# High parts of weight units written interleaved by element, and experts' second products on even and odd tokens

## The chip, the cores and the metric

One core of one Trainium2 chip runs the whole program once. The metric is the device time in microseconds (us) of that execution. TensorE (PE) multiplies, VectorE (DVE) and ScalarE (ACT) work on elements, GpSimd (POOL) does a little, SyncE (SP) issues the DMAs that bring weights from memory.

## The reference, cut to what matters

Two transformer-like blocks work on 256 tokens of width 1024, all in float32. The first block has two layers. Each has an input projection, windowed attention with a short convolution and a pooling branch, an output projection, and a feed-forward part with 16,384 experts ("peer"). The kernel computes that part as a dense product over all experts with the routing weights as a mask:

```python
q = (ht @ w_q)                                   # routing scores and a choice of 16 per head
act = jax.nn.gelu(einsum('td,thkd->thk', hc, expert_u[ec]))   # first product
y = einsum('thk,thkd->td', gc * act, expert_v[ec])            # second product
```

The second block has an input projection, a state-space mixer, an output projection, cross attention (products with wq, wk, wv, wo) and a gated feed-forward part (22 groups of two up-products and one down-product).

## The kernel before, in words

Weights come as **units** of 128 partitions x 1024 float32 (512 KB), in the order of the list `STREAM`, into eight slots of `ring`. A unit of a linear product holds eight slices of 128 x 128, one for each eighth `k` of the contraction.

A float32 product is made of three products of a shorter type (`fp32r`). A weight unit is split into a high part (`ring_hi`, four slots, written by ACT: `split_high` L352, in the expert stage `high` L1591) and a low part (`ring_lo`, which lies in the same bytes as `ring`, written by DVE as unit minus high part: `split_low` L357, in the expert stage `low` L1680). The operand is split in the same way (`H_HI`, `H_LO` in `normed`; for the experts' second product `E_HI`, `E_LO` in `work`). For each slice PE then does high x high, high x low and low x high. Each matmul is preceded by a weight load (LDWEIGHTS) of the 128 x 128 operand that stays in the array, while the other operand (256 or 512 columns) streams past.

Three helpers do nearly all of the work. `unit_product` (L315 to L317): the weight slice stays, 256 tokens stream past. L315 and L316 load the same slice of `ring_hi`, L317 loads a slice of `ring_lo`. `unit_spread` (L327 to L329) is the same for the down-products of the second block's feed-forward part. `unit_wide` (L340 to L342) is for the experts' second products: 128 tokens of `E_HI` or `E_LO` stay, 512 columns of `ring_hi` or `ring_lo` stream past; tokens 0 to 127 are `tt` = 0, tokens 128 to 255 are `tt` = 1.

The expert stage runs in steps. A step does two first products (48 matmuls of 256 columns) and two second products (24 matmuls of 512 columns), and there are 42 such steps in each layer (L1597, the gelu between them, runs once in a step). Before them stand 44 expert units of each layer whose first products are made early (`ahead`, L1250 with plain float32 operands and L1253 to L1255), and the 44 second-product units that belong to them. In all, a layer has 128 second-product units. Behind the expert stage, the result `Y` (tokens on partitions) is turned back by 16 transposes a layer (the `pe.transpose` behind the expert loop; in the trace L1575, 32 in all) and written to PSUM.

The order on each engine is written out by hand with semaphores: ACT waits for a unit to land and for its `ring_hi` slot to come free, DVE waits for ACT, PE waits for DVE ("split"). SP loads unit n as soon as unit n-8 is used.

Where things lie matters for one step of the argument: all weight slices and all slices of `work` start at multiples of 128 elements from the start of the arena. `normed` starts 112 elements past such a multiple (behind `pad_normed`), and `Arena.passing()` moves other operands to the same place: attention output (`MIX`), the second block's memory operand (`MN_HI`, the array's operand in L2462 to L2464, cross attention's values), and the hidden units of the feed-forward part (`F`).

Of the kernel before, what the change touches and what calls it, by code (L numbers as in the profile page):

```python
# [22 lines left out]
ALU = mybir.AluOpType  # L23
# [7 lines left out]
P = 128  # L31
T = 256
# [60 lines left out]
HOIST_AT = 14  # L93
PREPARE_AT = 34
PRE = 3


def expert_unit(i):
# [54 lines left out]
def program(nc, wstream, consts, mixconst, crow, xT, memT, pos, vec2, s5b, s5c, wglu, wdt, out):  # L153
    ctx = ExitStack()
    with ctx:
# [118 lines left out]
        class Tiles:  # L274
# [14 lines left out]
            def linear(self, pe, u0, n, hi, lo, s0, behind=None):  # L289
# [20 lines left out]
        def unit_product(pe, dst, u, hi, lo):  # L310

            w_hi, w_lo = parts_of(u)
            for k in range(KD):
                o = slice(k * P, (k + 1) * P)
                pe.matmul(dst, w_hi[:, o], hi[:, k, :], start=(k == 0), stop=False)  # L315
                pe.matmul(dst, w_hi[:, o], lo[:, k, :], start=False, stop=False)  # L316
                mm = pe.matmul(dst, w_lo[:, o], hi[:, k, :], start=False, stop=(k == KD - 1))  # L317
            return mm

        def unit_spread(pe, u, hi, lo, first, last, done=None):  # L320

            w_hi, w_lo = parts_of(u)
            for k in range(KD):
                o = slice(k * P, (k + 1) * P)
                dst = PS[:, 4 + k // 2, (k % 2) * T:(k % 2 + 1) * T]

                pe.matmul(dst, w_hi[:, o], hi, start=(first and k % 2 == 0), stop=False, skip_group_check=True)  # L327
                pe.matmul(dst, w_hi[:, o], lo, start=False, stop=False, skip_group_check=True)  # L328
                mm = pe.matmul(dst, w_lo[:, o], hi, start=False, stop=last, skip_group_check=True)  # L329
                if done and k % 2 and k < KD - 1:  # L330
                    mm.then_inc(S(done), 1)
            return mm

        def unit_wide(pe, u, hi, lo, first, last, done=None):

            w_hi, w_lo = parts_of(u)
            for n in range(2):
                for tt in range(TT):
                    t, o, dst = slice(tt * P, (tt + 1) * P), slice(n * 512, (n + 1) * 512), PS[:, 4 + 2 * tt + n, :]
# [147 lines left out]
        def unit_group(pe, units, outs, starts):  # L487

            for k in range(KD):
                o = slice(k * P, (k + 1) * P)  # L490
                pe.wait_ge(S("h_low"), k + 1)
                for u, dst, first in zip(units, outs, starts):
                    w_hi, w_lo = parts_of(u)
                    pe.matmul(dst, w_hi[:, o], H_HI[:, k, :], start=(first and k == 0), stop=False, skip_group_check=True)  # L494
                    pe.matmul(dst, w_hi[:, o], H_LO[:, k, :], start=False, stop=False, skip_group_check=True)  # L495
# [132 lines left out]
        for layer in range(DEPTH):  # L628
# [26 lines left out]
            with nc.Block() as block:  # L655
# [31 lines left out]
                def _(pe):  # L687
# [140 lines left out]
                    for k, ready, n in ((6, "pool_low", 1), (7, "pool_low", 2), (0, "mix_low", 1), (1, "mix_low", 2),  # L828
                                        (2, "mix_low", 3), (4, "conv_low", 1), (5, "conv_low", 2), (3, "mix_low", 4)):
                        o = slice(k * P, (k + 1) * P)  # L830
                        pe.wait_ge(S(ready), n)
                        for i in range(PRE):
                            if k == 6:
                                if i == 2:
                                    pe.wait_ge(S("z_copied"), CONV_B)
                                else:
                                    pe.wait_ge(S("conv_mixed"), i + 1)
                                pe.wait_ge(S("split"), N_IN + i - PRE + 1)
                            w_hi, w_lo = parts_of(S_OUT + i)
                            dst = PS[:, 2 + i, 0:T]  # L840
                            pe.matmul(dst, w_hi[:, o], MIX_HI[:, k, :], start=(k == 6), stop=False, skip_group_check=True)
                            pe.matmul(dst, w_hi[:, o], MIX_LO[:, k, :], start=False, stop=False, skip_group_check=True)
# [643 lines left out]
            with nc.Block() as block:  # L1486
# [45 lines left out]
                def _(pe):  # L1532
# [5 lines left out]
                    def first_product(i, r, bank):  # L1538
                        for e in range(2):
                            made_before(pe, i + e, r)  # L1540
                            unit_product(pe, PS[:, bank, e * T:(e + 1) * T], S_EXP + i + e, H_HI, H_LO)\
# [43 lines left out]
                def _(sc):  # L1585
                    def high(i, r):

                        u = S_EXP + i
                        sc.wait_ge(loaded[u % SLOTS], 16 * (u // SLOTS + 1) + 16 * r)
                        sc.wait_ge(units_used, r * SLOTS + (u - HIGHS + 1))  # L1590
                        sc.activation(RING_HI[:, u % HIGHS, :], RING[:, u % SLOTS, :], ACT.Copy)\  # L1591
                            .then_inc(S("high"), 1)

                    def gelu(q, done):
# [81 lines left out]
                def _(dve):  # L1676
                    def low(i, r):
                        u = S_EXP + i
                        dve.wait_ge(S("high"), r * SLOTS + (i + 1 - V0 - PRE))
                        dve.tensor_tensor(RING_LO[:, u % SLOTS, :], RING[:, u % SLOTS, :],  # L1680
                                          RING_HI[:, u % HIGHS, :].bitcast(F32), ALU.subtract).then_inc(S("split"), 1)

                    def weight_ahead(p):

# [210 lines left out]
        with nc.Block() as block:  # L1895
# [10 lines left out]
            def _(pe):  # L1906
# [116 lines left out]
                def out_group(k):  # L2023
# [4 lines left out]
                    for i in range(PRE):  # L2028
                        w_hi, w_lo = parts_of(I_OUT + i)
                        dst = PS[:, 2 + i, 0:T]  # L2030
                        pe.matmul(dst, w_hi[:, o], MIX_HI2[:, k, :], start=(k == 0), stop=False, skip_group_check=True)
                        pe.matmul(dst, w_hi[:, o], MIX_LO[:, k, :], start=False, stop=False, skip_group_check=True)
# [399 lines left out]
        with nc.Block() as block:  # L2432
# [6 lines left out]
            def _(pe):  # L2439
# [92 lines left out]
                for k in range(KD):  # L2532
                    o = slice(k * P, (k + 1) * P)
                    pe.wait_ge(S("o_low"), k + 1)
                    for i in range(PRE):
                        w_hi, w_lo = parts_of(I_XO + i)
                        dst = PS[:, 4 + i, 0:T]
                        pe.matmul(dst, w_hi[:, o], OX_HI[:, k, :], start=(k == 0), stop=False)
                        pe.matmul(dst, w_hi[:, o], OX_LO[:, k, :], start=False, stop=False)
# [389 lines left out]
```

## Time and profile before

| | us |
|---|---|
| median of 3 runs | 2432.15 |
| lowest and highest of them | 2429.12, 2435.14 |
| the profiled execution | 2441.18 |
| its span, first to last instruction | 2439.4 |
| PE busy in it | 2361.4 |

The profile is one execution. The sums are made against its 2441.18 us, which is 9 us above the median; the 1.8 us between its time and its span lie around the program. Matmuls are pipelined, so the time that a matmul "took" (283 ns, say) is its latency, and several overlap. The pace is what counts: the time from one matmul's start to the next one's. It is read from the timeline, as the difference of two start times divided by the number of matmuls between them.

### The profile page before, as it was taken

To read this page: it belongs to the slowest core of one execution; us is meant where nothing else is said; L and a number is where in the kernel's file an instruction comes from. 1 tells how busy PE (TensorE), PEld (TensorE's weight loads), DVE (VectorE), ACT (ScalarE), POOL (GpSimd) and SP (SyncE) were. 2 spreads that over 40 slices of the span, in tenths; PEclk is the share of its full clock that TensorE was granted. 3 is DMA by queue.
4 is the path that set the end of the run, shared out by engine and by line. 5 is a ranking of instruction groups with operands and counts; after the bars stand their busy time and mean duration, and the time that the engine had idled before them with its cause. 6 is when DMAs were issued, how large, how long until landed. Compare 5 with 4: busy or idle time off the path is not lost. (4 is left out here: it accounts for less than half of the span.)

```text
span 2439.4 us, 39506 instructions
## 1 busy us (share of the span) xinstructions
PE 2361.4 (97%) x15756; PEld 2179.5 (89%) x15756; DVE 1714.9 (70%) x2863; ACT 1130.5 (46%) x1631; POOL 148.5 (6%) x205
## 2 busy tenths in 40 slices
PE   5989999999999999999999999999999999999998
PEld 5879898889999999889899889999999888998998
DVE  7979887676666666678988676556766566655665
ACT  4542355444444444565155444445444423545544
POOL 0000352000000000000055000000000000000000
PEclk8989999999999999999999999999999999999999
DMA  9365445786666666434534686655555523343553
GB/s 357 139 229 167 149 133 168 267 292 241 233 241 232 240 233 223 151 113 150 180 123 137 201 308 207 217 203 189 189 189 189 190 78 104 130 150 134 184 190 104
DMA packets 133556, 460.67 MB, mean 189 GB/s; under 512 B 15152, under 2 KB 16432, under 8 KB 132912
## 3 DMA queue, kind: packets, MB, share of 16 engines
q1 hardware_dynamic: 133424, 458.90, 55.1%
q8 instruction: 84, 1.38, 0.2%
q14 instruction: 48, 0.39, 0.0%
HBM read 445.73 MB, written 13.11 MB: 188 GB/s over the span
## 5 line engine op out<-in xcount | busy, mean ns | idle before, releaser
L1680 DVE TENSOR_TENSOR ring_lo<-ring,ring_hi 128x1024 fp32r<-128x1024 f32 x421 | 507.1, 1223 | 392.6 <-ACT ring_hi L1591 392.6
L315 PE MATMUL banks<-normed_lo,ring_hi 128*128 128x256 f32 x2096 | 593.3, 283 | 1.2 <-DVE ring_lo L357 0.8
L316 PE MATMUL banks<-normed_lo,ring_hi 128*128 128x256 f32 x2096 | 589.1, 281 | 0.0
L317 PE MATMUL banks<-normed_lo,ring_lo 128*128 128x256 f32 x2096 | 589.0, 281 | 0.0
L1591 ACT ACTIVATE ring_hi<-ring 128x1024 fp32r<-128x1024 f32 x421 | 435.9, 1056 | 170.1 <-PE banks L342 156.9
L340 PE MATMUL banks<-ring_hi,work_lo 128*128 128x512 f32 x1024 | 399.4, 390 | 8.2 <-DVE work_lo L1701 4.6
L315 PEld LDWEIGHTS banks<-normed_lo,ring_hi 128*128 128x128 f32 x2096 | 396.8, 189 | 6.7 <-issue 1.3
L317 PEld LDWEIGHTS banks<-normed_lo,ring_lo 128*128 128x128 f32 x2096 | 400.5, 191 | 0.0
L341 PE MATMUL banks<-ring_lo,work_lo 128*128 128x512 f32 x1024 | 399.1, 390 | 0.0
L342 PE MATMUL banks<-ring_hi,work_lo 128*128 128x512 f32 x1024 | 399.0, 390 | 0.0
L316 PEld LDWEIGHTS banks<-normed_lo,ring_hi 128*128 128x128 f32 x2096 | 395.4, 189 | 3.4
L357 DVE TENSOR_TENSOR ring_lo<-ring,ring_hi 128x1024 fp32r<-128x1024 f32 x185 | 225.1, 1222 | 74.4 <-ACT ring_hi L352 73.9
L352 ACT ACTIVATE ring_hi<-ring 128x1024 fp32r<-128x1024 f32 x185 | 194.9, 1055 | 94.3 <-PE banks L317 54.1
L340 PEld LDWEIGHTS banks<-ring_hi,work_lo 128*128 128x128 f32 x1024 | 192.8, 188 | 46.0 <-DVE work_lo L1701 5.4
L342 PEld LDWEIGHTS banks<-ring_hi,work_lo 128*128 128x128 f32 x1024 | 192.8, 188 | 40.2
L341 PEld LDWEIGHTS banks<-ring_lo,work_lo 128*128 128x128 f32 x1024 | 192.4, 188 | 36.4
L1597 ACT ACTIVATE work<-banks 128x512 f32<-128x512 f32 x84 | 50.2, 598 | 370.6 <-PE banks L317 370.6
L1376 POOL TENSOR_TENSOR one_hots<-one_hots,routes 128x512 f32<-128x512 f32 x128 | 136.8, 1069 | 349.6 <-DVE one_hots L1462 343.0
L1462 DVE TENSOR_TENSOR one_hots<-routes,banks 128x1024 f32<-128x1024 f32 x128 | 149.2, 1209 | 11.5 <-ACT routes L1338 9.2
L1278 PE MATMUL banks<-one_hots 128*128 128x128 f32 x1024 | 135.1, 275 | 2.9 <-POOL one_hots L1376 2.7
L1250 PE MATMUL banks<-work,ring 128*128 128x256 f32 x608 | 131.9, 379 | 0.0
L1250 PEld LDWEIGHTS banks<-work,ring 128*128 128x128 f32 x608 | 115.2, 190 | 15.5
(395 smaller groups left out, 3677.5 us busy)
## 6 DMA issues: line engine op xcount, KB each, us to landing
ring<-wstream SPq DMA_DIRECT2D x716, 512.0 KB, 3.3
arena<-wstream SPq DMA_DIRECT2D x96, 512.0 KB, 5.3
spill<-one_hots SPq DMA_DIRECT2D x44, 256.0 KB, 4.2
rstd<-spill SPq DMA_DIRECT2D x16, 256.0 KB, 3.8
pool_and_keys<-spill SPq DMA_DIRECT2D x14, 256.0 KB, 3.9
routes<-spill SPq DMA_DIRECT2D x14, 256.0 KB, 4.8
residual<-xT SPq DMA_DIRECT2D x1, 1024.0 KB, 7.8
arena<-mixconst SPq DMA_DIRECT2D x2, 512.0 KB, 4.4
```

The source lines that it names most:

```text
L315: pe.matmul(dst, w_hi[:, o], hi[:, k, :], start=(k == 0), stop=False)
L316: pe.matmul(dst, w_hi[:, o], lo[:, k, :], start=False, stop=False)
L317: mm = pe.matmul(dst, w_lo[:, o], hi[:, k, :], start=False, stop=(k == KD - 1))
L340: pe.matmul(dst, hi[:, t], w_hi[:, o], start=first, stop=False)
L341: pe.matmul(dst, hi[:, t], w_lo[:, o], start=False, stop=False)
L342: mm = pe.matmul(dst, lo[:, t], w_hi[:, o], start=False, stop=last)
L352: act.mark(act.eng.activation(RING_HI[:, u % HIGHS, :], RING[:, u % SLOTS, :], ACT.Copy), "high")
L357: v.mark(v.eng.tensor_tensor(RING_LO[:, u % SLOTS, :], RING[:, u % SLOTS, :], RING_HI[:, u % HIGHS, :].bitcast(F32), ALU.subtract), "split")
L1250: mm = pe.matmul(dst, RING[:, u % SLOTS, o], H32[:, k, :], start=(k == 0), stop=(k == KD - 1))
L1462: v.mark(dve.tensor_tensor(hots[g % HOTS], J[:, 0:2, 4 * g:4 * g + 4].unsqueeze(3) .to_broadcast([P, 2, 4, P]), IOTA_BANK.unsqueeze(1).uns ...
L1591: sc.activation(RING_HI[:, u % HIGHS, :], RING[:, u % SLOTS, :], ACT.Copy)\
L1680: dve.tensor_tensor(RING_LO[:, u % SLOTS, :], RING[:, u % SLOTS, :], RING_HI[:, u % HIGHS, :].bitcast(F32), ALU.subtract).then_inc(S("spli ...
```

## The change

The high part of a unit is no longer written slice after slice. With `b` = 2, the slices 2a and 2a+1 lie interleaved: element 0 of one, element 0 of the other, element 1 of the one and so on. With `b` = 4 four slices do. ACT writes the high part with that step, DVE reads it with that step where it makes the low part, and PE's weight load reads 128 elements that lie 2 (or 4) elements apart. The low part and the unit stay as they are. `b` is 2 for layer 0 and for the second block, 4 for layer 1, and 1 (as before) for units that stream past (experts' second products, cross attention's values). In `unit_wide` the operand that stays takes every second token: `tt` = 0 the even ones, `tt` = 1 the odd ones, so its load too reads elements two apart. The result then has even tokens in one half and odd ones in the other, and the transposes at the end write every second column of PSUM. No instruction is added or removed, and no wait.

```diff
+TURNS = (2, 4, 2)
+def turns(u):
+    w = STREAM[u]
+    if w < BASE2:
+        e = w % PER_LAYER - U_EXP
+        return 1 if e >= N_EXP - 2 or (e >= 2 and (e - 2) % 4 >= 2) else TURNS[w // PER_LAYER]
+    return 1 if V_XV <= w - BASE2 < V_XO else TURNS[DEPTH]
...
+        def in_turns(high, b):
+            return high.rearrange("p (a m b) -> p a b m", m=P, b=b)
+        def side_by_side(w, b):
+            return w.rearrange("p (a b m) -> p a b m", m=P, b=b)
+        def part(high, k, b):
+            return in_turns(high, b)[:, k // b, k % b]
...
-                pe.matmul(dst, w_hi[:, o], hi[:, k, :], start=(k == 0), stop=False)
-                pe.matmul(dst, w_hi[:, o], lo[:, k, :], start=False, stop=False)
+                pe.matmul(dst, part(w_hi, k, b or turns(u)), hi[:, k, :], start=(k == 0), stop=False)
+                pe.matmul(dst, part(w_hi, k, b or turns(u)), lo[:, k, :], start=False, stop=False)
                 mm = pe.matmul(dst, w_lo[:, o], hi[:, k, :], start=False, stop=(k == KD - 1))
...
-                    pe.matmul(dst, hi[:, t], w_hi[:, o], start=first, stop=False)
-                    pe.matmul(dst, hi[:, t], w_lo[:, o], start=False, stop=False)
-                    mm = pe.matmul(dst, lo[:, t], w_hi[:, o], start=False, stop=last)
+                    pe.matmul(dst, part(hi, tt, TT), w_hi[:, o], start=first, stop=False)
+                    pe.matmul(dst, part(hi, tt, TT), w_lo[:, o], start=False, stop=False)
+                    mm = pe.matmul(dst, part(lo, tt, TT), w_hi[:, o], start=False, stop=last)
...
-            act.mark(act.eng.activation(RING_HI[:, u % HIGHS, :], RING[:, u % SLOTS, :], ACT.Copy), "high")
+            b = turns(u)
+            act.mark(act.eng.activation(in_turns(RING_HI[:, u % HIGHS, :], b), side_by_side(RING[:, u % SLOTS, :], b),
+                                        ACT.Copy), "high")
...
-            v.mark(v.eng.tensor_tensor(RING_LO[:, u % SLOTS, :], RING[:, u % SLOTS, :],
-                                       RING_HI[:, u % HIGHS, :].bitcast(F32), ALU.subtract), "split")
+            b = turns(u)
+            v.mark(v.eng.tensor_tensor(side_by_side(RING_LO[:, u % SLOTS, :], b), side_by_side(RING[:, u % SLOTS, :], b),
+                                       in_turns(RING_HI[:, u % HIGHS, :], b).bitcast(F32), ALU.subtract), "split")
...
-                            mm = pe.transpose(PS[:, k // 2, (k % 2) * T + tt * P:(k % 2) * T + (tt + 1) * P],
+                            mm = pe.transpose(part(PS[:, k // 2, (k % 2) * T:(k % 2 + 1) * T], tt, TT),
                                               Y[:, tt, k * P:(k + 1) * P], ident)
```

The same edit stands in `unit_spread`, `unit_group`, the expert stage's `high` and `low`, and three places where an output projection begins.

## Rows read from the trace of the kernel before

**Rows 1.** The page: span, then busy time, share and instructions of each engine.
```profile
span 2439.4 us, 39506 instructions
PE 2361.4 (97%) x15756; PEld 2179.5 (89%) x15756; DVE 1714.9 (70%) x2863; ACT 1130.5 (46%) x1631; POOL 148.5 (6%) x205
```

**Rows 2.** What PE waited for: matmul, releaser, us in total, times, longest.
```profile
PE banks L441 <- PEq L523: 16.9, 1, 16.9
PE banks L423 <- ACT normed L568: 11.5, 1, 11.5
...
PE banks L315 <- DVE ring_lo L357: 0.8, 1, 0.8
```

**Rows 3.** Stretches: length, busy time and instructions by engine, granted clock, DMA.
```profile
600.00:611.10 11.10, 11.10 (x73) 10.17 (x73) 7.08 (x9) 5.14 (x6) 0.00 (x0) 1.00 0.69 234
2250.00:2430.00 180.00, 178.83 (x1508) 178.63 (x1507) 118.70 (x174) 89.74 (x132) 0.00 (x0) 0.99 0.48 160
```

**Rows 4.** The page's costliest groups: form, count | busy us, mean ns | idle, releaser.
```profile
L1680 DVE TENSOR_TENSOR ring_lo<-ring,ring_hi 128x1024 fp32r<-128x1024 f32 x421 | 507.1, 1223 | 392.6 <-ACT ring_hi L1591 392.6
L315 PE MATMUL banks<-normed_lo,ring_hi 128*128 128x256 f32 x2096 | 593.3, 283 | 1.2 <-DVE ring_lo L357 0.8
...
L1591 ACT ACTIVATE ring_hi<-ring 128x1024 fp32r<-128x1024 f32 x421 | 435.9, 1056 | 170.1 <-PE banks L342 156.9
L340 PE MATMUL banks<-ring_hi,work_lo 128*128 128x512 f32 x1024 | 399.4, 390 | 8.2 <-DVE work_lo L1701 4.6
...
L357 DVE TENSOR_TENSOR ring_lo<-ring,ring_hi 128x1024 fp32r<-128x1024 f32 x185 | 225.1, 1222 | 74.4 <-ACT ring_hi L352 73.9
L352 ACT ACTIVATE ring_hi<-ring 128x1024 fp32r<-128x1024 f32 x185 | 194.9, 1055 | 94.3 <-PE banks L317 54.1
...
L1597 ACT ACTIVATE work<-banks 128x512 f32<-128x512 f32 x84 | 50.2, 598 | 370.6 <-PE banks L317 370.6
```

**Rows 5.** Timeline (start us, us, engine, instruction): 234 second-product matmuls, first, last.
```profile
452.14 0.39 PE L340 MATMUL banks<-ring_hi,work_lo 128*128 128x512 f32 x1
...
504.96 0.39 PE L342 MATMUL banks<-ring_hi,work_lo 128*128 128x512 f32 x1
```

**Rows 6.** Timeline: 48 matmuls of an expert step's first products; 1316 of the last feed-forward part.
```profile
702.39 0.28 PE L315 MATMUL banks<-normed_lo,ring_hi 128*128 128x256 f32 x1
...
707.93 0.28 PE L317 MATMUL banks<-normed_lo,ring_lo 128*128 128x256 f32 x1
...
2260.05 0.28 PE L328 MATMUL banks<-part_at,ring_hi 128*128 128x256 f32 x1
...
2414.93 0.28 PE L329 MATMUL banks<-part_at,ring_lo 128*128 128x256 f32 x1
```

**Rows 7.** Timeline: 82 matmuls at the start of layer 0's routing product, first and last.
```profile
158.91 0.28 PE L494 MATMUL banks<-normed_lo,ring_hi 128*128 128x256 f32 x1
...
168.09 0.28 PE L315 MATMUL banks<-normed_lo,ring_hi 128*128 128x256 f32 x1
```

**Rows 8.** Timeline: unbroken runs of plain float32 matmuls of 256, 128 and 1 columns.
```profile
209.76 15.49 PE L1250 MATMUL banks<-work,ring 128*128 128x256 f32 x71
168.44 1.05 PE L1219 MATMUL banks<-pool_and_keys,arena 128*128 128x128 f32 x8
...
1949.87 3.73 PE L423 MATMUL banks<-consts_sb,normed 128*128 128x1 f32 x32 [0.41 <-DVE residual L1861]
```

**Rows 9.** Timeline: 11 matmuls of cross attention's values, first and last.
```profile
2174.07 0.39 PE L2463 MATMUL banks<-ring_lo,part_at 128*128 128x512 f32 x1
...
2176.37 0.39 PE L2464 MATMUL banks<-ring_hi,part_at 128*128 128x512 f32 x1
```

**Rows 10.** Groups by form, ACT: a copy that scatters, and one that doesn't.
```profile
L1352 ACT ACTIVATE arena<-banks 128x512 f32<-128x512 f32 x128 | 75.8, 596 | 102.4 <-PE banks L1278 101.4
...
L895 ACT ACTIVATE arena<-banks 128x512 f32<-128x512 f32 x16 | 8.9, 595 | 0.9 <-PE banks L752 0.7
```

**Rows 11.** Groups by form, PE: the transposes behind the experts.
```profile
L1575 PE MATMUL banks<-consts_sb,arena 128*128 128x128 f32 x32 | 3.9, 275 | 0.0
```

More of the change, by code:

```diff
@@ L305, in linear, with unit_product @@
                     behind(pe, n - 1)
+        def in_turns(high, b):
[4 more added lines that the diff above has]
+            return in_turns(high, b)[:, k // b, k % b]
         def parts_of(u):
             return RING_HI[:, u % HIGHS, :], RING_LO[:, u % SLOTS, :]
-        def unit_product(pe, dst, u, hi, lo):
+        def unit_product(pe, dst, u, hi, lo, b=None):
             w_hi, w_lo = parts_of(u)
@@ L325, in unit_spread @@
                 dst = PS[:, 4 + k // 2, (k % 2) * T:(k % 2 + 1) * T]
-                pe.matmul(dst, w_hi[:, o], hi, start=(first and k % 2 == 0), stop=False, skip_group_check=True)
-                pe.matmul(dst, w_hi[:, o], lo, start=False, stop=False, skip_group_check=True)
+                pe.matmul(dst, part(w_hi, k, turns(u)), hi, start=(first and k % 2 == 0), stop=False, skip_group_check=True)
+                pe.matmul(dst, part(w_hi, k, turns(u)), lo, start=False, stop=False, skip_group_check=True)
                 mm = pe.matmul(dst, w_lo[:, o], hi, start=False, stop=last, skip_group_check=True)
@@ L338, in unit_wide @@
                 for tt in range(TT):
[L339 to L342 removed]
+                    o, dst = slice(n * 512, (n + 1) * 512), PS[:, 4 + 2 * tt + n, :]
+                    pe.matmul(dst, part(hi, tt, TT), w_hi[:, o], start=first, stop=False)
+                    pe.matmul(dst, part(hi, tt, TT), w_lo[:, o], start=False, stop=False)
+                    mm = pe.matmul(dst, part(lo, tt, TT), w_hi[:, o], start=False, stop=last)
                     if done and n + tt < 2:
@@ L493, in unit_group @@
                     w_hi, w_lo = parts_of(u)
-                    pe.matmul(dst, w_hi[:, o], H_HI[:, k, :], start=(first and k == 0), stop=False, skip_group_check=True)
-                    pe.matmul(dst, w_hi[:, o], H_LO[:, k, :], start=False, stop=False, skip_group_check=True)
+                    pe.matmul(dst, part(w_hi, k, turns(u)), H_HI[:, k, :], start=(first and k == 0), stop=False, skip_group_check=True)
+                    pe.matmul(dst, part(w_hi, k, turns(u)), H_LO[:, k, :], start=False, stop=False, skip_group_check=True)
                     mm = pe.matmul(dst, w_lo[:, o], H_HI[:, k, :], start=False, stop=(k == KD - 1),
@@ L840, in _ @@
                             dst = PS[:, 2 + i, 0:T]
-                            pe.matmul(dst, w_hi[:, o], MIX_HI[:, k, :], start=(k == 6), stop=False, skip_group_check=True)
-                            pe.matmul(dst, w_hi[:, o], MIX_LO[:, k, :], start=False, stop=False, skip_group_check=True)
+                            pe.matmul(dst, part(w_hi, k, turns(S_OUT + i)), MIX_HI[:, k, :], start=(k == 6), stop=False, skip_group_check=True)
+                            pe.matmul(dst, part(w_hi, k, turns(S_OUT + i)), MIX_LO[:, k, :], start=False, stop=False, skip_group_check=True)
                             mm = pe.matmul(dst, w_lo[:, o], MIX_HI[:, k, :], start=False, stop=(k == 3),
@@ L1540, in first_product @@
                             made_before(pe, i + e, r)
-                            unit_product(pe, PS[:, bank, e * T:(e + 1) * T], S_EXP + i + e, H_HI, H_LO)\
+                            unit_product(pe, PS[:, bank, e * T:(e + 1) * T], S_EXP + i + e, H_HI, H_LO,
+                                         TURNS[layer])\
                                 .then_inc(units_used, 1)
@@ L1590, in high @@
                         sc.wait_ge(units_used, r * SLOTS + (u - HIGHS + 1))
-                        sc.activation(RING_HI[:, u % HIGHS, :], RING[:, u % SLOTS, :], ACT.Copy)\
+                        b = turns(u + SLOTS * (r if isinstance(r, int) else AHEAD))
+                        sc.activation(in_turns(RING_HI[:, u % HIGHS, :], b), side_by_side(RING[:, u % SLOTS, :], b),
+                                      ACT.Copy)\
                             .then_inc(S("high"), 1)
@@ L1679, in low @@
                         dve.wait_ge(S("high"), r * SLOTS + (i + 1 - V0 - PRE))
-                        dve.tensor_tensor(RING_LO[:, u % SLOTS, :], RING[:, u % SLOTS, :],
-                                          RING_HI[:, u % HIGHS, :].bitcast(F32), ALU.subtract).then_inc(S("split"), 1)
+                        b = turns(u + SLOTS * r)
+                        dve.tensor_tensor(side_by_side(RING_LO[:, u % SLOTS, :], b), side_by_side(RING[:, u % SLOTS, :], b),
+                                          in_turns(RING_HI[:, u % HIGHS, :], b).bitcast(F32), ALU.subtract)\
+                            .then_inc(S("split"), 1)
                     def weight_ahead(p):
@@ L2030, in out_group @@
                         dst = PS[:, 2 + i, 0:T]
-                        pe.matmul(dst, w_hi[:, o], MIX_HI2[:, k, :], start=(k == 0), stop=False, skip_group_check=True)
-                        pe.matmul(dst, w_hi[:, o], MIX_LO[:, k, :], start=False, stop=False, skip_group_check=True)
+                        pe.matmul(dst, part(w_hi, k, turns(I_OUT + i)), MIX_HI2[:, k, :], start=(k == 0), stop=False, skip_group_check=True)
+                        pe.matmul(dst, part(w_hi, k, turns(I_OUT + i)), MIX_LO[:, k, :], start=False, stop=False, skip_group_check=True)
                         mm = pe.matmul(dst, w_lo[:, o], MIX_HI2[:, k, :], start=False, stop=(k == KD - 1),
@@ L2537, in _ @@
                         dst = PS[:, 4 + i, 0:T]
-                        pe.matmul(dst, w_hi[:, o], OX_HI[:, k, :], start=(k == 0), stop=False)
-                        pe.matmul(dst, w_hi[:, o], OX_LO[:, k, :], start=False, stop=False)
+                        pe.matmul(dst, part(w_hi, k, turns(I_XO + i)), OX_HI[:, k, :], start=(k == 0), stop=False)
+                        pe.matmul(dst, part(w_hi, k, turns(I_XO + i)), OX_LO[:, k, :], start=False, stop=False)
                         mm = pe.matmul(dst, w_lo[:, o], OX_HI[:, k, :], start=False, stop=(k == KD - 1))
```

## The prediction, made before the changed kernel ran

> **What bounds the kernel now.** I read the page's busy times first, then PE's waits, then two stretches by engine, then the timeline for the pace of the matmuls. PE is busy 2361.4 of 2439.4 us [rows 1], and its waits are short and lie at the ends of stages: the largest are 16.9 and 11.5 us at the start, while waits for a low part of a weight unit add up to 0.8 us [rows 2]. In an expert step of 11.10 us PE is busy all the time, DVE 7.08 and ACT 5.14 us; in the last feed-forward part PE is busy 178.8 of 180 us, DVE 118.7, ACT 89.7 [rows 3]. So the time is a number of matmuls times their pace, and the change, which adds no instruction, acts through the pace.
>
> The pace has to be read from starts, because the 283 and 390 ns of the groups [rows 4] are latencies. Second products: 233 gaps from 452.14 to 504.96 us, 52.82 us, **226.7 ns** each [rows 5]. First products of an expert step: 47 gaps in 5.54 us, 117.9 ns; the last feed-forward part: 1315 gaps in 154.88 us, **117.8 ns** [rows 6]. Check: 48 x 117.8 + 24 x 226.7 ns = 5.65 + 5.44 = 11.09 us, the step.
>
> Two rows show that these paces hold an excess. The same linear product, with the same operands, runs at 81 gaps in 9.18 us, **113.3 ns**, at the start of layer 0's routing product [rows 7]. Plain float32 matmuls of 256 columns, which take twice as long per column, run at (15.49 - 0.38) / 70 = 215.9 ns [rows 8]; that is as much streaming as 512 columns of the short type, and 10.8 ns less than the second products need. And there is little room under 113.3: float32 matmuls of a single column, with almost nothing to stream, still follow each other in (3.73 - 0.26) / 31 = 112 ns, and those of 128 columns in (1.05 - 0.27) / 7 = 111 ns [rows 8]; 0.26 and 0.27 are the last one's own time. That is the weight load's own pace. So a matmul of 256 columns has little room over its load, and a load that gets longer is paid at once, 48 times in a step.
>
> What the excess is, the trace doesn't say outright. It depends on where and when the two operands are read: 113.3 against 117.8 ns with the same instructions [rows 6, 7], and 2.30 us / 10 = 230 ns where the form of the second products is used with another place of the operand that stays (cross attention's values) [rows 9]. My reading: the load and the stream read one memory, and at the short type the stream has no slack, so each meeting of the two costs it. The stream goes through its addresses at twice the pace of the load (256 elements beside 128), so it passes the load's place in every matmul. In the float32 runs both go at one pace and there is no excess [rows 8]. A load that reads every second element goes through addresses at the stream's pace too: it can keep its distance.
>
> The Trainium skill speaks against this reading. "TensorE: Matmul & The Clock Gate", section "Step-by-step: what each phase is for", says that PE has two read ports and that loading the next weights takes no bandwidth from the running matmul. By that rule the excess is no contention and the change moves nothing: 2432 us, which is the second rival below. That the same instructions run at 113.3 and at 117.8 ns doesn't fit the rule well; no row has a 512-column stream without loads beside it, so it isn't refuted.
>
> **Part by part.** Counts first. A layer has 14 + 8 + 16 projection units and 84 first-product units, 122; the second block has 32 projection units and 66 of the feed-forward part, 98. Each has 24 matmuls, 16 of them with a strided load (L317's load stays as it is). Second products: 2 layers x 128 units x 12 = 3072 matmuls, all with a load two apart.
>
> Linear units two apart, at 117.8 ns now for certain: layer 0's 84 first-product units and 66 units of the feed-forward part, 150 x 16 = 2400 strided loads. Ends: 117.8 ns (no gain) and the load's own 111 ns; below nothing, see the rivals. I take 113.3 ns, the pace that the same operands show [rows 7]: 2400 x 4.5 ns = 10.8 us, at most 16.3. The other 70 units (layer 0's and the second block's projections), 1120 loads, run partly at either pace already; I count half: 560 x 4.5 = 2.5 us.
>
> Layer 1, four apart: 122 x 16 = 1952 loads. Such a load goes through addresses at twice the stream's pace, so the two pass each other again, as often as now or more. I take 0; ends: a gain of 8.8 us (1952 x 4.5 ns) and the loss of the third rival.
>
> Second products: from 226.7 to between 215.9 and 237.5 ns (the excess gone, or doubled), -33 to +33 us. I take two thirds of the gain, 7.2 ns, since the nearest row is that of the float32 runs, but there the stream has slack that it hasn't here: 3072 x 7.2 = 22.1 us.
>
> ACT's high parts, 342 of 606, are written with a step and DVE reads them with it. The count of elements is the same, so a gain is excluded. The nearest row: ACT's copy that scatters its elements in groups of four to places far apart takes 596 ns, a plain one 595 [rows 10]. I take 0. If each of these instructions doubled (+1.06 us on ACT, +1.22 on DVE [rows 4]), a step has two such units: DVE 7.08 + 2.44 = 9.5, ACT 5.14 + 2.1 = 7.3 us, both under 11.1 [rows 3], hidden by PE. In the feed-forward stretch the some 60 units would add 73 us to DVE's 118.7, 192 of 180 us: 12 us over, and some 10 more at the ends of other stages, so 0 to +22 us. ACT's slots hide the rest: ACT waits for PE there, 54.1 us [rows 4].
>
> The transposes behind the experts, 32, write every second column. At about 111 ns each (the pace of 128 columns [rows 8]) they cost 3.6 us now; ends 0 and +3.6 us (a doubling), I take 0: 32 instructions of 3.9 us busy in all [rows 11]. "Advanced Engine Details and Errata", section "PSUM Cachelines", of the Trainium skill says that any non-contiguous pattern there slows matmuls significantly; by it the sum would lose up to the 3.6 us. No row shows it.
>
> Sum: 10.8 + 2.5 + 0 + 22.1 = 35.4 us less. The profiled execution goes from 2441.2 to 2405.8 us; it is 9.0 above the median, so the median goes from 2432.15 to **2397 us**. With all ends on the good side: 16.3 + 1120 x 6.8 ns (7.6) + 8.8 + 33 = 66, so 2366.
>
> **The rivals.** First, *layer 1's loads slow down*. A load four apart covers 2048 bytes of a partition. The fastest pass through memory in any row is a second product's stream, 2048 bytes in 226.7 ns [rows 5]; a load two apart covers 1024 bytes in about 111 ns, the same pace; four apart asks for twice that. If no read goes faster, the load takes 227 ns instead of 111, and the linear matmul waits for it: 1952 x (227 - 118) = +213 us, with the gains elsewhere 2432 - 35 + 213 = 2610 us. It decides from 35.4 us / 1952 = 18 ns more per load in layer 1; a smaller slowing only eats the gain. For it: the pace of 256 columns has no room. Against it: no row shows a slow read by step, and ACT's scattered copy isn't slowed [rows 10]. "Advanced Engine Details and Errata", section "SBUF Cachelines", of the Trainium skill says that at least two accesses must fall on a line of 16 bytes to hide the memory's latency: two apart meets that, four apart doesn't. No row of a load shows it. Chance 0.12.
>
> Second, *nothing changes*: the excess is a fixed cost of handing over the weights, whatever their places, and steps are free. 2432 us, within 2425 to 2439. For it: the paces are very even through whole stages [rows 5, 6]. Against it: 113.3 and 230 ns [rows 7, 9]. Chance 0.15.
>
> Third, *more meetings*: the cost of a load beside a stream grows with the memory that it covers. Second products then double their excess, 3072 x 10.8 = +33 us; linear loads two apart have 117.8 - 108 = 9.8 ns of excess (108 is half of 215.9), doubled: 3520 x 9.8 = +34; four apart three times as much more: 1952 x 29 = +57. Together +124, 2556 us. Against it: the stream and a strided load move at one pace, so a meeting should part them. Chance 0.07.
>
> Fourth, *DVE becomes late* with strided reads: +22 us on an otherwise unmoved PE, 2454 us. Chance 0.03.
>
> **How the numbers follow.** The forecast has 0.63; its own range is 2366 to 2424 (only layer 0's and the feed-forward units gain, 8 us). The range reaches to the second and fourth rival and leaves out the first and third, 0.19 together: 2360 to 2460 us. About 0.3%, 7 us, is what a measurement here can tell from no change. Faster by more than that: the forecast, 0.63. Within: 0.15. Slower: 0.12 + 0.07 + 0.03 = 0.22.
>
> **What would show it.** In the profile after: the second products' pace at 218 to 221 ns where [rows 5] has 226.7; the linear pace near 114 to 116 ns where [rows 6] has 117.8, in the feed-forward part and layer 0's steps; layer 1's first products at 117.8 still; a step in layer 0 of about 48 x 114.8 + 24 x 219.5 ns = 10.8 us; L1591, L352, L1680 and L357 at their 1056, 1055, 1223 and 1222 ns [rows 4]. It is wrong if layer 1's steps grow beyond 11.1 us (first or third rival), if all paces stay (second), or if PE waits for a low part by more than a few us (fourth).

## The result, and the profile after

The changed kernel takes **2688.3 us** (2684.8 to 2689.6) against 2433.6 us: 1.104 times as long, 95% interval 1.102 to 1.107. It was forecast at 2397 us, inside 2360 to 2460. The first rival, with its 2610 us, named where it happened, in layer 1's loads, and had 0.12.

First the page of the changed kernel: busy times, then the groups that answer to [rows 4]. Line numbers have moved: L337 to L339 are `unit_product`, L362 to L364 `unit_wide`, L1618 and L375 ACT's high parts, L1709 and L382 DVE's low parts.

```profile
span 2687.2 us, 39506 instructions
PE 2614.6 (97%) x15756; PEld 2431.4 (90%) x15756; DVE 1811.7 (67%) x2863; ACT 1257.5 (47%) x1631; POOL 148.7 (6%) x205
...
L1709 DVE TENSOR_TENSOR ring_lo<-ring,ring_hi 128x1024 fp32r<-128x1024 f32 x421 | 578.2, 1391 | 496.3 <-ACT ring_hi L1618 494.9
L338 PE MATMUL banks<-normed_lo,ring_hi 128*128 128x256 f32 x2096 | 692.3, 330 | 0.0
L337 PE MATMUL banks<-normed_lo,ring_hi 128*128 128x256 f32 x2096 | 690.5, 329 | 1.0 <-DVE ring_lo L382 0.8
L339 PE MATMUL banks<-normed_lo,ring_lo 128*128 128x256 f32 x2096 | 589.6, 281 | 0.0
L338 PEld LDWEIGHTS banks<-normed_lo,ring_hi 128*128 128x128 f32 x2096 | 526.2, 251 | 1.8
```

PE is as busy as before (97%), it has the same 15756 matmuls, and it waits no longer for low parts (0.8 us). So the 248 us between the two profiled executions are pace. The two lines that load a strided high part, L337 and L338, went from 283 and 281 ns to 329 and 330 in the mean; L339, which loads the contiguous low part, stays at 281. A mean over layers hides where that is, so next come two expert steps: length, busy time and instructions by engine, granted clock, DMA. The first is in layer 0 (two apart), the second in layer 1 (four apart).

```profile
710.61:721.92 11.31, 11.31 (x74) 10.35 (x72) 7.07 (x9) 5.30 (x6) 0.00 (x0) 1.00 0.64 231
1709.69:1724.55 14.86, 14.86 (x73) 13.95 (x73) 7.47 (x7) 6.81 (x7) 0.00 (x0) 1.00 0.43 141
```

A step of 11.09 us [rows 3] became 11.31 us in layer 0 and **14.86 us** in layer 1, at the full granted clock in both. The timeline of layer 1's step (start us, us, engine, instruction) shows it matmul by matmul:

```profile
1711.80 0.28 PE L339 MATMUL banks<-normed_lo,ring_lo 128*128 128x256 f32 x1
1711.92 0.40 PE L337 MATMUL banks<-normed_lo,ring_hi 128*128 128x256 f32 x1
1712.16 0.40 PE L338 MATMUL banks<-normed_lo,ring_hi 128*128 128x256 f32 x1
1712.39 0.28 PE L339 MATMUL banks<-normed_lo,ring_lo 128*128 128x256 f32 x1
1712.51 0.40 PE L337 MATMUL banks<-normed_lo,ring_hi 128*128 128x256 f32 x1
```

From L337 to L338 and from L338 to L339 it takes 235 ns, from L339 to the next L337 0.12 us. Two of three gaps have doubled, as two of three loads have a step. The loads of the same triple show which (PEld; a load starts beside an earlier matmul):

```profile
1711.81 0.31 PEld L337 LDWEIGHTS banks<-normed_lo,ring_hi 128*128 128x128 f32 x1
1712.02 0.33 PEld L338 LDWEIGHTS banks<-normed_lo,ring_hi 128*128 128x128 f32 x1
1712.26 0.21 PEld L339 LDWEIGHTS banks<-normed_lo,ring_lo 128*128 128x128 f32 x1
1712.39 0.31 PEld L337 LDWEIGHTS banks<-normed_lo,ring_hi 128*128 128x128 f32 x1
```

After a load with a step the next load starts 0.21 and 0.24 us later, after the contiguous one 0.13 us. What counts is the sum: a triple took 3 x 117.8 = 353 ns and takes 0.59 us (1711.92 to 1712.51).

In layer 0's step the 48 linear matmuls run from 710.61 to 716.20 us and the next step begins at 721.92:

```profile
710.61 0.28 PE L337 MATMUL banks<-normed_lo,ring_hi 128*128 128x256 f32 x1
...
716.20 0.28 PE L339 MATMUL banks<-normed_lo,ring_lo 128*128 128x256 f32 x1
716.32 0.40 PE L362 MATMUL banks<-ring_hi,work_lo 128*128 128x512 f32 x1
...
721.92 0.28 PE L337 MATMUL banks<-normed_lo,ring_hi 128*128 128x256 f32 x1
```

5.59 us / 47 = 118.9 ns where [rows 6] has 117.8, and (721.92 - 716.32) / 24 = **233.3 ns** where [rows 5] has 226.7. Both parts of the change that should bring something cost something.

The account: both traces hold the same 15756 matmuls in the same order, so they can be matched one by one. Of the 248 us, 158 lie in layer 1's 42 steps, which is 42 x (14.86 - 11.09). Another 69 lie between layer 0's experts and layer 1's first second product, where 38 projection units have 608 strided loads (at 117 ns more each that would be 71). Layer 0's steps lost 10, the early second products (44 units a layer) 5, the second block 5, and what stands ahead of layer 0's second products 2.

### The profile page after: what moved, and what is told of

Read it like the earlier page. It is cut to its first block and busy times, and to the rows that moved or that the text cites. A ratio compares the mean times of both kernels' runs of the same rounds, so it can differ in the third digit from the quotient of the medians.

```text
span 2687.2 us, 39506 instructions
## 1 busy us (share of the span) xinstructions
PE 2614.6 (97%) x15756; PEld 2431.4 (90%) x15756; DVE 1811.7 (67%) x2863; ACT 1257.5 (47%) x1631; POOL 148.7 (6%) x205
## 5 line engine op out<-in xcount | busy, mean ns | idle before, releaser
L1709 DVE TENSOR_TENSOR ring_lo<-ring,ring_hi 128x1024 fp32r<-128x1024 f32 x421 | 578.2, 1391 | 496.3 <-ACT ring_hi L1618 494.9
L338 PE MATMUL banks<-normed_lo,ring_hi 128*128 128x256 f32 x2096 | 692.3, 330 | 0.0
L337 PE MATMUL banks<-normed_lo,ring_hi 128*128 128x256 f32 x2096 | 690.5, 329 | 1.0 <-DVE ring_lo L382 0.8
L339 PE MATMUL banks<-normed_lo,ring_lo 128*128 128x256 f32 x2096 | 589.6, 281 | 0.0
L1618 ACT ACTIVATE ring_hi<-ring 128x1024 fp32r<-128x1024 f32 x421 | 517.6, 1284 | 116.0 <-PE banks L364 97.3
L338 PEld LDWEIGHTS banks<-normed_lo,ring_hi 128*128 128x128 f32 x2096 | 526.2, 251 | 1.8
L337 PEld LDWEIGHTS banks<-normed_lo,ring_hi 128*128 128x128 f32 x2096 | 509.8, 243 | 6.3 <-issue 1.3
L339 PEld LDWEIGHTS banks<-normed_lo,ring_lo 128*128 128x128 f32 x2096 | 412.2, 197 | 0.0
L362 PE MATMUL banks<-ring_hi,work_lo 128*128 128x512 f32 x1024 | 405.3, 396 | 4.9 <-PEq L1209 3.7
L364 PE MATMUL banks<-ring_hi,work_lo 128*128 128x512 f32 x1024 | 404.8, 395 | 0.0
L363 PE MATMUL banks<-ring_lo,work_lo 128*128 128x512 f32 x1024 | 404.6, 395 | 0.0
L382 DVE TENSOR_TENSOR ring_lo<-ring,ring_hi 128x1024 fp32r<-128x1024 f32 x185 | 253.9, 1376 | 100.5 <-ACT ring_hi L375 99.3
L375 ACT ACTIVATE ring_hi<-ring 128x1024 fp32r<-128x1024 f32 x185 | 243.4, 1317 | 100.6 <-PE banks L339 56.2
L362 PEld LDWEIGHTS banks<-ring_hi,work_lo 128*128 128x128 f32 x1024 | 198.8, 194 | 43.8 <-issue 4.0
L364 PEld LDWEIGHTS banks<-ring_hi,work_lo 128*128 128x128 f32 x1024 | 198.4, 194 | 41.1
L363 PEld LDWEIGHTS banks<-ring_lo,work_lo 128*128 128x128 f32 x1024 | 198.7, 194 | 37.8
```

Of the source, the lines that this page charges most:

```text
L337: pe.matmul(dst, part(w_hi, k, b or turns(u)), hi[:, k, :], start=(k == 0), stop=False)
L338: pe.matmul(dst, part(w_hi, k, b or turns(u)), lo[:, k, :], start=False, stop=False)
L362: pe.matmul(dst, part(hi, tt, TT), w_hi[:, o], start=first, stop=False)
L363: pe.matmul(dst, part(hi, tt, TT), w_lo[:, o], start=False, stop=False)
L364: mm = pe.matmul(dst, part(lo, tt, TT), w_hi[:, o], start=False, stop=last)
L375: act.mark(act.eng.activation(in_turns(RING_HI[:, u % HIGHS, :], b), side_by_side(RING[:, u % SLOTS, :], b), ACT.Copy), "high")
```

## The experiments

**Layer 1 two apart, as the rest.**

```diff
-TURNS = (2, 4, 2)
+TURNS = (2, 2, 2)
```

> Layer 1 interleaved by two as the rest is, nothing else. Theory (a load four apart is slow, 235 ns instead of some 119): 1952 loads x 116 ns = 226 us less than the changed kernel's 2688, so 2462 us. Rival (layer 1 is slow for another reason, its place or its order): it stays near 2688 us and L337, L338 of layer 1 keep 235 ns.

Measured: 2470.9 us, 1.0149 (1.0126 to 1.0172) times before. So four apart instead of two in layer 1 costs 2688.3 - 2470.9 = 217 us, and the change with two apart everywhere 37 us. Layer 1's step (first matmul of two steps) is layer 0's:

```profile
1708.07 0.28 PE L337 MATMUL banks<-normed_lo,ring_hi 128*128 128x256 f32 x1
...
1719.38 0.28 PE L337 MATMUL banks<-normed_lo,ring_hi 128*128 128x256 f32 x1
```

11.31 us. It is the step of four, not the layer.

**Layer 1 eight apart.**

```diff
-TURNS = (2, 4, 2)
+TURNS = (2, 8, 2)
```

> Layer 1 interleaved by eight (elements 32 bytes apart), nothing else. Theory (the load is slow because each element lies in another small line of memory, which eight apart doesn't make worse): 2688 us, layer 1's strided matmuls stay at 235 ns, ACT's and DVE's instructions there at 2067 and 2034 ns. Rival of the prediction (the load has a fastest pace in bytes passed over): 4096 bytes instead of 2048, the load takes some 455 ns, 1952 x 220 ns = +430 us, 3115 us.

Measured, in one execution: 2702.4 us; layer 1's step took 15.13 us (1700.56 to 1715.69), where four apart had 14.86. Twice the bytes passed over cost 14 us more, not 430. The price of a strided load is no pace in bytes, which is how the prediction's first rival got its 227 ns; that this came near the measured 235 was an accident of four apart. The load loses half its pace at four and hardly more at eight.

**The second products alone.**

```diff
-TURNS = (2, 4, 2)
+TURNS = (1, 1, 1)
```

> Only the experts' second products take even and odd tokens; all units lie slice after slice as before. Theory (a load two apart disturbs a 512-column stream more than a contiguous one, 233.3 against 226.7 ns in the changed kernel): 3072 x 6.6 ns = +20 us, 2454 us. The prediction's reading (a load two apart keeps its distance from the stream): 2411 us. Third: the 6.6 ns came from the strided high parts around it, 2434 us.

Measured: 2437.7 us, 1.0015 (1.0002 to 1.0028). Neither +20 nor -22 us, and the step shows why:

```profile
707.29 0.28 PE L337 MATMUL banks<-normed_lo,ring_hi 128*128 128x256 f32 x1
...
712.62 0.28 PE L339 MATMUL banks<-normed_lo,ring_lo 128*128 128x256 f32 x1
712.74 0.39 PE L362 MATMUL banks<-ring_hi,work_lo 128*128 128x512 f32 x1
...
718.33 0.28 PE L337 MATMUL banks<-normed_lo,ring_hi 128*128 128x256 f32 x1
```

The second products run at (718.33 - 712.74) / 24 = 232.9 ns: the 6.2 ns per load are there, +19 us for 3072. But the first products, which are untouched here, run at 5.33 / 47 = **113.4 ns** instead of 117.8: -18 us for 4032. The two nearly cancel. The same instructions at the same places have two paces, as [rows 6, 7] showed. What decides between them is taken up under the version that beats both.

**The linear units alone, two apart.** `TURNS = (2, 2, 2)`, with the second products and the transposes as before the change.

> All weight units interleaved by two, the experts' second products as before. Theory from the changed kernel's stages (118.8 ns mean against 117.8 in layer 0's expert steps, 119.5 against 117.8 in the feed-forward part): some 8200 linear matmuls x 1.0 to 1.5 ns = +8 to +12 us, 2442 to 2446 us. The prediction's reading: 2421 us. If steps are free: 2434 us.

Measured: 2456.3 us, 1.0088 (1.0070 to 1.0106): slower, and by twice what was expected. A step took 11.19 us in the mean of the 84 (706.22 to 717.42 us is one), 0.10 more than before: 8 us in all. Linear matmuls are at 118.9 ns, and the second products behind them, untouched, went from 226.7 to 228.7. Matched matmul by matmul, the profiled execution is 18 us longer than the one before: 8 us in the steps, 8 in the second block (3 of these also in the run with the second products alone, where that block is untouched), 2 elsewhere. The medians differ by 23 us; the 4 us left are the distance of these two executions from their medians.

**ACT and DVE four apart, loads not.** In layer 1 PE reads the slices as if they were contiguous, so it multiplies mixed ones; the second products are as before the change.

```diff
-TURNS = (2, 4, 2)
+TURNS = (1, 4, 1)
...
-            return in_turns(high, b)[:, k // b, k % b]
+            return in_turns(high, 1)[:, k, 0]
```

> In layer 1 ACT writes the high parts four apart and DVE reads them so, but PE's loads still take 128 neighbouring elements (the high slices that PE multiplies are thus mixed, and the result of layer 1 is not the reference's); everything else as before. Theory (all of layer 1's loss is PE's loads): ACT's 1057 ns become 2067 and DVE's 1223 become 2034 in 122 units, both hidden beside PE, 2434 us. Rival (ACT or DVE come late): more than 2441 us, and PE's waits for a low part in the profile rise from 0.8 us.

Measured: 2456.8 us, 1.0088 (1.0052 to 1.0124). The theory fell in part: ACT and DVE are hidden in the steps (11.09 us in both layers) but not in layer 1's projections. First the wait that was 0.8 us in [rows 2], with the same columns:

```profile
PE banks L337 <- DVE ring_lo L382: 7.4, 6, 2.3
```

ACT's high parts in the stretch from 1010 to 1150 us (columns of [rows 4]):

```profile
L375 ACT ACTIVATE ring_hi<-ring 128x1024 fp32r<-128x1024 f32 x33 | 68.1, 2065 | 7.2 <-PE banks L868 4.9 <-PE banks L339 2.3
```

And 55 us of layer 1's projections, with the columns of [rows 3]:

```profile
1105.00:1160.00 55.00, 49.47 (x383) 47.22 (x383) 45.65 (x129) 39.31 (x49) 1.12 (x32) 0.94 0.37 125
```

A high part takes 2065 ns instead of 1055, the low part behind it 2029 instead of 1222, and PE waits; with the waits the granted clock is 0.94 in the mean of this stretch, between the full level and the half one, where the kernel before had 1.00. From the first transpose behind layer 0's experts to layer 1's first second product it takes 381.5 us (997.15 to 1378.63) instead of 361.4 (996.27 to 1357.63). These 20 us are most of the 23 between the medians. In the changed kernel this loss doesn't come on top: there PE itself is slow in layer 1 and its wait for low parts is 0.8 us in all.

**Loads and streams by themselves.** Two kernels append series of matmuls that feed nothing, behind the program's last matmul. The edit, for one series (`still` and `moves` are two halves of `ring_hi`):

```diff
+                for _ in range(12):
+                    pe.matmul(PS[:, 7, 0:2], apart(4), moves[:, 0:2], start=True, stop=True)
```

> The kernel with only the second products changed, and behind its last matmul 43 series of 24 matmuls in the short type that feed nothing: 2, 256 and 512 columns with loads 1, 2, 3, 4 and 8 elements apart, and 512 and 256 columns with loads 1 and 2 apart that start 16 to 112 elements further on. Theory (a line of memory serves up to four neighbouring elements, a new line for each element halves the load's pace): alone (2 columns) 112 ns for 1 and 2 apart, about 235 for 4 and 8, between them for 3; with 256 columns 114 to 120 for 1 and 2, 235 for 4 and 8; with 512 columns 227, 233, then somewhat more. Rival (the load's pace is limited in bytes passed over): 4 apart 230, 8 apart 455 alone. Rival (loads of any step are as quick alone, and only meeting the stream costs): 112 for all of them with 2 columns. On places: if the excess at 512 columns comes from where load and stream meet, the series with other starts differ by several ns, between 216 and 235; if it is a fixed price of a load, they are all at 227 (one apart) and 233 (two apart).

> The kernel before, with the last stream of a second product cut 128 + 384 in layer 0 and 384 + 128 in layer 1, and behind the last matmul series that feed nothing, each behind 24 matmuls of 512 columns so that the clock stays at its upper level: loads 1, 2, 4, 8 apart alone (2 columns), beside 512 and 256 columns; then a contiguous load beside a 256-column stream that is itself read 2, 4, 8 apart, or in runs of 2 of 8, 4 of 8 and 2 of 4 elements. Theory (a line of four elements, and a new line for each element costs two turns): loads alone 112, 112 to 118, 233, 238 ns; streams read 2 apart, and in runs of 2 of 8 and 4 of 8, stay below 130 ns, read 4 or 8 apart they take twice as long or more. Rival (bytes passed over set the pace): runs of 2 of 8 (4096 bytes) are as slow as 4 apart. On the cut: steps of layer 0 or layer 1 at 10.9 us if the moment decides, 11.1 us if not.

They take 2622.6 and 2579.6 us, series included, in one execution each. In the first kernel, behind the first series of two columns the granted clock fell to its half level, 0.50; the second kernel repeats the steps 1, 2, 4 and 8 with 512-column series (L2733) between, and has 1.00 in them. Its timeline, loads alone, 1, 2, 4 and 8 apart (L2737, L2740, L2743, L2746), then beside a 512-column stream, 1, 2 and 4 apart (L2749, L2752, L2755):

```profile
2426.97 1.40 PE L2737 MATMUL banks<-ring_hi 128*128 128x2 f32 x12
2433.82 1.46 PE L2740 MATMUL banks<-ring_hi 128*128 128x2 f32 x12
2440.69 2.73 PE L2743 MATMUL banks<-ring_hi 128*128 128x2 f32 x12
2448.86 2.79 PE L2746 MATMUL banks<-ring_hi 128*128 128x2 f32 x12
...
2458.67 5.60 PE L2749 MATMUL banks<-ring_hi 128*128 128x512 f32 x24
2469.56 5.76 PE L2752 MATMUL banks<-ring_hi 128*128 128x512 f32 x24
2480.60 5.80 PE L2755 MATMUL banks<-ring_hi 128*128 128x512 f32 x24
```

The first gaps of a two-column series are shorter, so its pace is read from the fifth start to the last: 0.78, 0.82, 1.63 and 1.67 us for 7 gaps, with starts to the nanosecond **111.7, 117.7, 233 and 238 ns** for a load alone. Beside 512 columns the pace is the length less the last one's own time (0.39 us), divided by the gaps: 226.5, 233.5 and 235 ns. A load four apart takes twice as long with nothing beside it. So it is the load itself that is slow, not its meeting with a stream. It is as slow at the half clock: the first kernel's series four and eight apart, at granted clock 0.50, took (2445.14 - 2439.56) / 24 = 233 and (2450.85 - 2445.14) / 24 = 238 ns.

Beside 512 columns, which take 227 ns anyhow, the slow load nearly fits; beside 256 columns it sets the pace. That is why the same step would be almost free in one kind of product and ruinous in the other. The first kernel has it beside 256 columns, at granted clock 1.00, 3, 4 and 8 apart:

```profile
2458.64 4.32 PE L2760 MATMUL banks<-ring_hi 128*128 128x256 f32 x24
2462.80 5.77 PE L2762 MATMUL banks<-ring_hi 128*128 128x256 f32 x24
2468.40 5.96 PE L2764 MATMUL banks<-ring_hi 128*128 128x256 f32 x24
```

From one start to the next, divided by 24, that is 173, 233 and 241 ns (the last up to 2474.19). Three apart hints at what the price goes by. Count the groups of four neighbouring elements that the 128 loaded ones lie in: 64 for two apart, 96 for three, 128 for four and for eight. At 233 / 128 = 1.82 ns a group, that gives 117, 175, 233 and 233 ns; 118, 173, 233 and 238 were measured (three apart beside 256 columns, the others alone). For 32 groups, contiguous, it would give 58, and 112 was measured, so there something else sets the pace. That fits a price per group; it isn't shown by more than these steps.

The same kernel's streams of 256 columns beside a contiguous load: contiguous (L2761), read 2 and 8 apart (L2767, L2773), in runs of 2 of 8 and of 4 of 8 elements (L2776, L2779).

```profile
2503.01 3.04 PE L2761 MATMUL banks<-ring_hi 128*128 128x256 f32 x24
2519.69 5.68 PE L2767 MATMUL banks<-ring_hi 128*128 128x256 f32 x24
2541.74 5.39 PE L2773 MATMUL banks<-ring_hi 128*128 128x256 f32 x24
2552.43 5.76 PE L2776 MATMUL banks<-ring_hi 128*128 128x256 f32 x24
2563.51 2.99 PE L2779 MATMUL banks<-ring_hi 128*128 128x256 f32 x24
```

(3.04 - 0.28) / 23 = 120 ns contiguous and 118 in runs of four; with an own time of the last of 0.40 to 0.42 us it is 229, 217 and 233 ns for the others. My expectation that two apart and runs of two would stay under 130 ns missed: for a stream of the short type two neighbours are too few and four are enough, a load is content with two. Both lose half their pace and then little more, and bytes passed over don't matter (4 of 8 passes over twice the bytes of the contiguous stream).

The first kernel's series on places, beside 512 columns: one apart, started 16 and 64 elements further on (L2776, L2788), then two apart, 64 and 80 further on (L2790, L2794).

```profile
2502.47 5.75 PE L2776 MATMUL banks<-ring_hi 128*128 128x512 f32 x24
2535.89 5.61 PE L2788 MATMUL banks<-ring_hi 128*128 128x512 f32 x24
2541.33 5.76 PE L2790 MATMUL banks<-ring_hi 128*128 128x512 f32 x24
2552.53 5.69 PE L2794 MATMUL banks<-ring_hi 128*128 128x512 f32 x24
```

One apart, the pace is between 227 (L2788, the lowest of the eight places) and 233 ns (L2776); two apart, between 230 (L2794, the lowest) and 234. Places matter by up to 7 ns, but no place brings the stream to 216 ns, and two apart is nowhere better than one apart at its best, which the kernel before has already. The same places beside 256 columns gave 113.5 to 120 ns for contiguous loads and 120 to 122 for loads two apart.

**A version that beats both.** If the moment at which a series begins decides its pace, the kernel before can be moved to the better one without any interleaving: the last 512-column matmul of each pair of second products, except a layer's last pair, is cut in two, 256 + 256 columns.

```diff
+                    if cut and n + tt == 2:
+                        pe.matmul(dst[:, 0:cut], lo[:, t], w_hi[:, o][:, 0:cut], start=False, stop=last)
+                        mm = pe.matmul(dst[:, cut:512], lo[:, t], w_hi[:, o][:, cut:512], start=False, stop=last)
+                        continue
```

> The kernel before; only the last 512-column matmul of every second product but the last is cut into two of 256 columns with the same load. In the run with the second products alone changed, the first products of the expert steps ran at 113.5 instead of 117.8 ns without any change of their own, which says that the pace depends on the moment at which the series begins. Theory (the moment decides, and a cut shifts it): steps of 11.09 us become 48 x 113.5 + 24 x 226.7 + some 9 ns for the cut = 10.90 us, 84 x 0.19 = -16 us, 2418 us. Rival (the pace followed from the strided loads before it, not from the moment): 84 x 9 ns = +1 us, 2435 us.

Measured: **2420.8 us**, 0.9945 (0.9926 to 0.9963) times before. A step, and the first and last of its 48 first products:

```profile
700.20:711.12 10.92, 10.92 (x75) 10.01 (x73) 7.07 (x9) 5.13 (x6) 0.00 (x0) 1.00 0.69 239
...
700.43 0.29 PE L316 MATMUL banks<-normed_lo,ring_hi 128*128 128x256 f32 x1
...
705.78 0.28 PE L318 MATMUL banks<-normed_lo,ring_lo 128*128 128x256 f32 x1
```

10.92 instead of 11.09 us, 84 x 0.17 = 14 us; the first products run at 5.35 / 47 = 113.8 ns, with no load made strided. The cuts 128 + 384 in layer 0 and 384 + 128 in layer 1, in the second kernel with the series, gave steps of 10.98 and 10.97 us. What stands just before a series isn't all of it: in the run with the second products alone, layer 0's first step still had (535.97 - 530.43) / 47 = 117.9 ns, and the first kernel with series, which has the same instructions up to its series, had (533.00 - 527.66) / 47 = 113.6 there. So the same instructions behind the same instructions can get either pace, and timing must come into it; which property of the timing, no run here parts.

## Why the prediction was wrong, point by point

- **What bounds the kernel** was right: the time is PE's pace, waits didn't change, and a load that gets longer is paid at once because 256 columns have no room over it (112 ns for the load alone [rows 8], 111.7 in the series).
- **Layer 1, four apart**: the term that failed. It was put at 0 with an end of +213 us, and it measured +217 us (2688.3 against 2470.9). The reading "load and stream pass each other as often as now" looked only at their meeting and took the load's own pace for given. A load four apart has half the pace, alone. The first rival had the size but not the cause: its pace in bytes fell with eight apart (+14 us where it gives +430). The Trainium skill's rule, "Advanced Engine Details and Errata", section "SBUF Cachelines", that two accesses must fall on one line of 16 bytes, said which loads would suffer, though not by how much: two apart costs a load 6 ns, four apart 122, and eight apart (also one access to a line) only 126. The trace agrees for loads and for DVE, and for ACT but for 9% at two apart; for a stream of the short type it doesn't, since two neighbours to a line halve its pace (229 against 120 ns). The rule stood in the prediction with "no row of a load shows it", and it should have had the larger chance: the row set against it, [rows 10], writes groups of four neighbours, which is no step of four.
- **Second products**: forecast 7.2 ns less per matmul, measured 6.6 ns more in the changed kernel and 6.2 alone. The step that failed is the reading of the 10.8 ns excess as a passing of the two, with the float32 runs as the nearest row. Those have a stream at half pace; of the eight places tried none is without the excess, and the lowest for two apart lies above the lowest for one apart (230 against 227 ns). So the excess isn't the fixed cost of the second rival; the third rival had the direction, with 10.8 ns. Why it is larger I can't say.
- **Linear units, two apart**: forecast 4.5 ns less for the strided loads, measured 118.9 against 117.8 ns over all linear matmuls of a step. The step that failed is the pace of 113.3 ns [rows 7], taken for what a load without meetings gives: contiguous loads reach it too, when a cut stands before them (113.8), and beside 256 columns loads two apart had 120 to 122 ns at every place tried.
- **ACT and DVE**: put at 0 with an end of +22 us. Two apart, ACT took 1154 ns (1055 before) and DVE 1223 (1222); four apart ACT nearly doubled, to 2067, and DVE took 2035. The changed kernel's groups of the second block's stretch from 2500 to 2660 us, two apart:

```profile
L375 ACT ACTIVATE ring_hi<-ring 128x1024 fp32r<-128x1024 f32 x57 | 65.8, 1154 | 17.7 <-PE banks L339 17.1
```

And of layer 1's from 1110 to 1200 us, four apart:

```profile
L375 ACT ACTIVATE ring_hi<-ring 128x1024 fp32r<-128x1024 f32 x17 | 35.1, 2067 | 17.3 <-PE banks L868 10.5 <-PE banks L339 6.8
L382 DVE TENSOR_TENSOR ring_lo<-ring,ring_hi 128x1024 fp32r<-128x1024 f32 x16 | 32.6, 2035 | 17.1 <-ACT ring_hi L375 16.6
```

  In the steps they stay hidden, as worked out. In layer 1's projections they wouldn't: some 23 us by themselves, hidden in the changed kernel only because PE is slower still. The "0" was right for this kernel by luck.
- **The transposes** were put at 0, and that held: 3.9 us busy before [rows 11], 4.0 after. What the Trainium skill says there ("Advanced Engine Details and Errata", section "PSUM Cachelines") shows no effect in this case: 16 transposes took 1.94 us in both traces.
- **The range** left out the first and third rival on purpose; of these the first came in its place and nearly its size, though not by its mechanism.

## What to carry to other kernels

Before a weight load is made strided, ask for its own pace: where the stream beside it is short enough that load and stream are nearly equal, any slowing of the load is the kernel's pace, and a probe of twelve matmuls with two columns, behind 512-column ones, measures it (112, 118, 233 and 238 ns for 1, 2, 4 and 8 float32 elements apart). A row that scatters groups of neighbours is no evidence for a step without neighbours. And two paces of the same instructions in one trace are a hint to look at what comes before each series, before anything is built on the better one.

## What the runs showed of the hardware that was not expected

A strided weight load's pace fits the number of groups of four neighbouring elements that it touches: 118, 173 and 233 ns for 64, 96 and 128 groups, and hardly more for 128 groups twice as far apart (238). Four and eight apart it is the same at half the granted clock. Matmuls of 256 short-type columns have two paces, 113.4 and 117.8 ns, with the same instructions and places; strided loads in the second products before them, or a cut of one matmul into 256 + 256 columns, gave the better one in all steps but one. A cut that adds a matmul to each step made the kernel 0.55% faster. And a short-type stream read in pairs is as slow as one read eight apart (233 and 217 ns), while runs of four of eight go at full pace (118 ns).
